# The second operand stage of a hybrid block turned without its norm: 1/rms at the gate's slabs and at down1's output, and operand pieces in other banks

**Profiler page.** How to read it: one execution, slowest core, us unless ns; L and a number is a source line. 1 busy time by engine, 2 the same in 40 slices (tenths; PEclk the granted TensorE clock), 3 DMA queues, 4 the chain that set the end, 5 groups by cost and what they waited for, 6 DMA issues and landing times.

```text
span 1277.0 us, 19283 instructions
## 1 busy us (share of the span) xinstructions
PE 1244.6 (97%) x7697; PEld 1097.6 (86%) x7697; DVE 853.7 (67%) x1328; ACT 581.0 (45%) x926; POOL 101.9 (8%) x101
## 2 busy tenths in 40 slices
PE   6999999999999999999999999999999999999997
PEld 6897999988888888887787998888788997999986
DVE  5886888797787777753424876357877676555544
ACT  6746545445622223222324752246345645444533
POOL 2040001100000000001100013001430000000000
PEclk9999999999999999999999999999999999999999
DMA  8444577776375568862342442333233553655562
GB/s 326 139 149 154 195 246 241 239 246 204 127 229 191 193 240 292 290 213 100 99 148 74 149 157 93 98 116 116 86 97 109 188 173 126 199 182 182 183 196 83
DMA packets 59752, 219.27 MB, mean 172 GB/s; under 512 B 6844, under 2 KB 7136, under 8 KB 58896
## 3 DMA queue, kind: packets, MB, share of 16 engines
q1 hardware_dynamic: 56736, 205.42, 49.2%
q0 software_dynamic: 2352, 11.76, 2.6%
q10 hardware_dynamic: 576, 0.88, 0.2%
HBM read 216.95 MB, written 1.07 MB: 171 GB/s over the span
## 4 chain that ended last, share of the span: by engine, by line
PE 86%; DVE 6%; ACT 5%; issue 2%; DMA 1%; POOL 0%; DVEq 0%; ACTq 0%
PE ps L2104 19%; PE ps L2106 18%; PE ps L2105 18%; PE ps L2152 4%; PE ps L2154 4%; PE ps L2153 4%; PE ps L2163 3%; PE ps L2165 3%; PE ps L2164 3%; ACT hi L697 2%; PE ps L2141 1%; PE ps L2140 1%; PE ps L2142 1%; PE ps L2632 1%; PE ps L2654 1%
## 5 line engine op out<-in xcount | busy, mean ns | idle before, releaser
L1301 DVE TENSOR_TENSOR lo<-raw,hi 128x1024 fp32r<-128x1024 f32 x315 | 389.8, 1238 | 291.2 <-ACT hi L697 290.9
L2104 PE MATMUL ps<-nh,hi 128*128 128x256 f32 (+1 forms) x1776 | 552.6, 311 | 8.3 <-DVE u L1412 2.9
L2106 PE MATMUL ps<-nl,hi 128*128 128x256 f32 (+1 forms) x1776 | 545.4, 307 | 0.0
L2105 PE MATMUL ps<-nh,lo 128*128 128x256 f32 (+1 forms) x1776 | 545.3, 307 | 0.0
L697 ACT ACTIVATE hi<-raw 128x1024 fp32r<-128x1024 f32 x315 | 332.7, 1057 | 448.2 <-PE ps L2106 248.4
L2104 PEld LDWEIGHTS ps<-nh,hi 128*128 128x128 f32 x1776 | 340.2, 192 | 38.8 <-issue 19.1
L2105 PEld LDWEIGHTS ps<-nh,lo 128*128 128x128 f32 x1776 | 340.4, 192 | 16.2 <-issue 1.0
L2106 PEld LDWEIGHTS ps<-nl,hi 128*128 128x128 f32 x1776 | 340.3, 192 | 15.4
L711 ACT ACTIVATE sg<-ps 128x256 f32<-128x256 f32 (+1 forms) x66 | 30.1, 456 | 132.1 <-PE ps L2106 132.0
L1288 DVE SCALAR_TENSOR_TENSOR raw<-raw,cvec 128x1024 f32<-128x1024 f32 x72 | 86.8, 1222 | 1.4
L1313 DVE TENSOR_TENSOR sg<-sg,ps 128x256 f32<-128x256 f32 (+1 forms) x66 | 33.6, 509 | 59.8 <-PE ps L2106 59.8
(11 more groups left out here) (373 smaller groups left out, 1318.4 us busy)
## 6 DMA issues: line engine op xcount, KB each, us to landing
raw<-in_up SPq DMA_DIRECT2D x132, 512.0 KB, 4.0
raw<-in_in SPq DMA_DIRECT2D x86, 512.0 KB, 3.5
raw<-in_w_ada SPq DMA_DIRECT2D x72, 512.0 KB, 4.6
raw<-in_down SPq DMA_DIRECT2D x66, 512.0 KB, 3.7
raw<-in_out SPq DMA_DIRECT2D x8, 512.0 KB, 3.7
raw<-in_hy_out SPq DMA_DIRECT2D x8, 512.0 KB, 3.8
raw<-in_da_out SPq DMA_DIRECT2D x8, 512.0 KB, 4.2
raw<-in_o SPq DMA_DIRECT2D x8, 512.0 KB, 3.5
```

Source lines behind the costliest of these rows:

```text
L1301: dve.tensor_tensor(lo[:, h, 0:w], raw[:, r, 0:w], hi[:, h, 0:w].bitcast(F32), ALU.subtract).then_inc(lo_done, 1)
L2104: mm(o, hi[:, h, wk], x_hi, start=first, stop=False)
L2105: mm(o, lo[:, h, wk], x_hi, start=False, stop=False)
L2106: return mm(o, hi[:, h, wk], x_lo, start=False, stop=last)
```

**Starting point.**

- median of 3 runs: 1277.33 us (1277.33 to 1279.48)
- the profiled execution: 1278.81 us, span 1277.0 us, mean granted clock 0.997
- PE busy: 1244.6 us, 97%
- DVE busy: 853.7 us, 67%
- ACT busy: 581.0 us, 45%
- POOL busy: 101.9 us, 8%
- HBM read: 216.95 MB, 171 GB/s over the span

**Task.**

```
x = x + mixed @ w_out                        # stage out1
h = x * rsqrt(mean(x*x) + eps) * norm_ffn    # the norm, per token
gate, up = split(h @ w_gate_up)              # stage up1, 2 x 2816 columns
x = x + (silu(gate) * up) @ w_down           # stage down1
...                                          # block 2: up2, down2, ..., o2
h = (x * 1/rms * gain) + shift               # before up3
```

**Patch.** It has three parts.

1. **The operand of up1 is turned without 1/rms.** `turned_rows` is a plain transpose of `xgr` by the identity, without `diag`. It no longer waits for root and inverse. The last piece's square, its root, and both `diag` come after the operand's remainders and after the splits of up1's slabs 1 and 2.
2. **1/rms comes in later.** After slab 1 of up1 TensorE multiplies ones by `diag` (2 products of 128 columns), which gives 1/rms of all tokens along the free axis, and VectorE copies it to `rinv`. At each gate slab VectorE multiplies the bank by `rinv` into `sg`, and ScalarE's silu runs in place on `sg`. That is 22 operations of 128x256 on DVE that were not there. At an up slab VectorE waits for the silu (`gate_open`). At down1's output `taken_normed` multiplies the bank by the per-token column while adding it to `xr`.
3. **Pieces into free banks.** Pieces 4 and 5 go into banks 3 and 2, which the stage in front has left, in both places; the order of the pieces for up1 changes; before up3 all six shifts are issued ahead of the turns.

Beside these a semaphore at `yrg` in the first mixer is replaced by another with the same wait.

The tables of the pieces (bank, first k, number of k, token block):

```diff
-PIECES = ((4, 0, 4, 0), (5, 4, 4, 0), (6, 0, 2, 1), (7, 2, 2, 1), (4, 4, 2, 1), (5, 6, 2, 1))
+PIECES = {"ffn1": ((4, 0, 4, 0), (6, 0, 2, 1), (7, 2, 2, 1), (5, 4, 4, 0), (3, 4, 2, 1), (2, 6, 2, 1)),
+          "pre3": ((4, 0, 4, 0), (5, 4, 4, 0), (6, 0, 2, 1), (7, 2, 2, 1), (3, 4, 2, 1), (2, 6, 2, 1))}
+PIECES_OF_PAIR = {"ffn1": (2, 3, 5, 6), "pre3": (3, 4, 5, 6)}
```

In `up(x)` of ScalarE:

```diff
-                if x.j % 2 == 0:
+                if x.name == "up1" and x.j % 2 == 0:
+                    act.wait_ge(bank_free[x.bank], x.use + 1)
+                    act.activation(sg[:, q % 2, 0:T], sg[:, q % 2, 0:T], ACT.Silu).then_inc(sem("gate_open"), 1)
+                    split(x.s + HL)
+                elif x.j % 2 == 0:
```

ScalarE between out1 and up1:

```diff
+            square1(0)
+            square1(1)
+            root1(0)
+            square1(2)
+            split(x.s - 1 + HL)
+            pieces_rounded("ffn1", None)
             split(x.s + HL)
+            square1(3)
+            root1(1)
```

In `up(x)` of VectorE, and the new helper for down1's output:

```diff
+                if x.name == "up1" and x.j % 2 == 0:
+                    dve.wait_ge(slab_used, x.s + 1)
+                    dve.tensor_tensor(sg[:, q % 2, 0:T], got(x), rinv[:, :], ALU.mult).then_inc(bank_free[x.bank], 1)
                 if x.j % 2:
                     g = st[x.name][x.j - 1]
-                    dve.wait_ge(bank_free[g.bank], g.use + 1)
+                    if x.name == "up1":
+                        dve.wait_ge(sem("gate_open"), q + 1)
+                    else:
+                        dve.wait_ge(bank_free[g.bank], g.use + 1)
...
+            def taken_normed(x, b):
+                bank_done(x, b, 3)
+                dve.scalar_tensor_tensor(piece(xr, b), ps[:, b, :], small[:, INV1 + b // 2:INV1 + b // 2 + 1],
+                                         piece(xr, b), ALU.mult, ALU.add).then_inc(bank_free[b], 1)
```

VectorE between out1 and up1:

```diff
             taken(x, 2, 0)
+            times_row(x, 2, xgr, row_ffn)
+            taken(x, 3, 0)
+            times_row(x, 3, xgr, row_ffn)
             row_inverse("ffn1", 0, ROOT1, INV1)
+            piece_remainders("ffn1")
+            split(x.s - 1 + HL)
+            part("ffn1", SQ1 + 2, 3, PART1 + 1)
+            split(x.s + HL)
             diagonal("ffn1", 1, 0, INV1)
-            taken(x, 3, 0)
-            part("ffn1", SQ1 + 2, 3, PART1 + 1)
-            times_row(x, 2, xgr, row_ffn)
-            times_row(x, 3, xgr, row_ffn)
             row_inverse("ffn1", 1, ROOT1 + 1, INV1 + 1)
             diagonal("ffn1", 2, 1, INV1 + 1)
-            piece_remainders("ffn1")
-            split(x.s - 1 + HL)
-            split(x.s + HL)
+            dve.wait_ge(sem("stat"), since("stat", "ffn1") + 1)
+            after(step(dve.tensor_copy(rinv[:, :], ps[:, 7, 0:T])))
```

TensorE:

```diff
+            def turned_rows(n):
+                bank, k0, kn, tt = PIECES["ffn1"][n]
+                rows_ready(n, "ffn1", since("xg", "ffn1"), 0)
+                for j in range(kn):
+                    o = pe.transpose(ps[:, bank, j * P:j * P + P], xgr[:, tt, (k0 + j) * P:(k0 + j) * P + P], ident)
+                o.then_inc(sem("piece_made"), 1)
...
             for x in fed(st["up1"], "ffn1"):
+                if x.j == 1:
+                    pe.wait_ge(sem("diag_ready"), 2)
+                    for tt in range(2):
+                        o = mm(ps[:, 7, tt * P:tt * P + P], cc("ones", P), diag[:, tt, :], start=True, stop=True)
+                    o.then_inc(sem("stat"), 1)
...
-            for n in range(4):
+            for n in (0, 1, 2, 3, 5, 4):
                 shifts(n)
             for n in range(6):
-                if n >= 4:
-                    shifts(n)
-                turned_by("pre3", n, xgr, 2, since("xg", "rows2"), 4, True)
+                turned_by(n)
```

More of the change, by code:

```diff
@@ L118 @@
     "acc": dict(mix1=6, ffn1=2, pre2c=7, pre2x=4, post2=8, rows2=4, rows3=2),
[L119 removed]
+    "stat": dict(mix1=1, ffn1=1, pre2c=1),
     "root": dict(mix1=1, ffn1=2, pre2c=1, pre2x=4, post2=8, rows2=4, rows3=2),
@@ L754, in pieces_rounded @@
             def pieces_rounded(m, between):
-                for n, (bank, k0, kn, tt) in enumerate(PIECES):
+                for n, (bank, k0, kn, tt) in enumerate(PIECES[m]):
                     act.wait_ge(sem("piece_made"), since("piece_made", m) + n + 1)
@@ L761, in pieces_rounded @@
                        .then_inc(sem("nh"), 1)
-                    if n == 1:
+                    if between and n == 1:
                         between()
@@ L1553, in _ @@
                     dve.wait_ge(sem("yroot_ready"), 1)
-                    dve.reciprocal(yrg[:, :, :], yroot[:, :, :]).then_inc(sem("yrg_ready"), 1)
-                    dve.wait_ge(sem("yrg_ready"), 1)
+                    after(step(dve.reciprocal(yrg[:, :, :], yroot[:, :, :])))
                     dve.wait_ge(sem("gated_ready"), 1)
@@ L1653, in _ @@
             dve.wait_ge(sem("rows_landed"), 48)
-            taken(x, 0, 3)
-            taken(x, 1, 3)
-            taken(x, 2, 3)
+            taken_normed(x, 0)
+            taken_normed(x, 1)
+            taken_normed(x, 2)
             times_row(x, 2, xgf, row_final)
-            taken(x, 3, 3)
+            taken_normed(x, 3)
             split(x.s - 1 + HL)
@@ L2215, in hidden_ready, with rows_ready @@
                 return lambda k: pe.wait_ge(sem("hl_done"), PAIRS[name] + k + 1)
-            def turned_by(m, n, src, diags, gains, pooled, shift):
-                bank, k0, kn, tt = PIECES[n]
-                pe.wait_ge(sem("diag_ready"), diags + tt + 1)
+            def rows_ready(n, m, gains, pooled):
+                bank, k0, kn, tt = PIECES[m][n]
                 if tt:
@@ L2225, in turned_by @@
                     pe.wait_ge(sem("xg_pool"), pooled + k0 // 4 + 1)
-                if not shift and n >= 4:
-                    pe.wait_ge(sem("nl"), since("nl", m) + n - 3)
+            def turned_rows(n):
[4 more added lines that the diff above has]
+                o.then_inc(sem("piece_made"), 1)
+            def turned_by(n):
+                bank, k0, kn, tt = PIECES["pre3"][n]
+                pe.wait_ge(sem("diag_ready"), 2 + tt + 1)
+                rows_ready(n, "pre3", since("xg", "rows2"), 4)
                 for j in range(kn):
                     k = k0 + j
-                    o = mm(ps[:, bank, j * P:j * P + P], src[:, tt, k * P:k * P + P], diag[:, tt, :],
-                           start=not shift, stop=not shift or j == kn - 1)
+                    o = mm(ps[:, bank, j * P:j * P + P], xgr[:, tt, k * P:k * P + P], diag[:, tt, :],
+                           start=False, stop=j == kn - 1)
                 o.then_inc(sem("piece_made"), 1)
@@ L2462, in _ @@
             pe.wait_ge(sem("pt_copied"), 3)
-            for n in range(len(PIECES)):
-                turned_by("ffn1", n, xgr, 0, since("xg", "ffn1"), 0, False)
-            for x in fed(st["up1"], "ffn1"):
+            last = st["out1"][-1]
+            for n, (bank, k0, kn, tt) in enumerate(PIECES["ffn1"]):
+                if bank < 4:
+                    pe.wait_ge(bank_free[bank], last.uses[bank] + 1)
+                turned_rows(n)
+            for x in fed(st["up1"], "ffn1"):
+                if x.j == 1:
[3 more added lines that the diff above has]
+                    o.then_inc(sem("stat"), 1)
                 if x.j == 40:
@@ L2732, in shifts @@
             def shifts(n):
-                bank, k0, kn, tt = PIECES[n]
-                if n >= 4:
-                    pe.wait_ge(sem("nl"), since("nl", "pre3") + n - 3)
+                bank, k0, kn, tt = PIECES["pre3"][n]
+                if bank < 4:
+                    pe.wait_ge(bank_free[bank], st["o2"][-1].uses[bank] + 1)
                 mm(ps[:, bank, 0:kn * P].rearrange("p (k n) -> p k n", k=kn), ident,
```

10 lines of the change are left out of this document (4 added, 6 removed).

**After the run.** The kernel needs nearly the same time, 0.35% more.

The changed kernel takes **1283.28 us** (median of five runs, 1281.93 to 1284.45), beside 1277.36 (1277.33 to 1280.22) for the kernel before on the same chip. The ratio is 1.0035, with a 95% interval of 1.0025 to 1.0046: slower by 4.5 us, 3.2 to 5.9. The forecast was 1280.8 us, that is, slower by 3.4.

The account below looks back on a forecast made before the run. TensorE, busy 97% of the span, was taken as the bound. Out1 to the end of up1 +3.9 us and the gap before up3 -0.5 sum to +3.4; against the median 1277.33, 1280.8 us, range 1278.0 to 1284.8.

Parts of the forecast that it names:

- The gap out1 to up1: Between out1 and up1: plain transposes without the wait for `diag` let up1 start sooner; gain 1.6 us.
- The collision: Between out1 and up1: GpSimd's product holds up `times_row` of bank 2, 0.64 us alone, to end at about 129.54.
- The start of up1: First slabs of up1: two products with ones cost 0.5 us; slab 3's late `lo` costs 0.9, counted in the chain.
- the next term: The term for up1 as a chain of DVE and ScalarE, said to contain the 0.9 us already.
- up1 as a chain of DVE and ScalarE: In up1 until the chunks end: DVE with hand-overs takes 17.78 us per six slabs, PE 17.28; longer by 0.5.
- the hand-over: Even slabs of up1: DVE's multiplication, ScalarE's silu and `hi`, then DVE's `lo`; 1.80 us from multiplication's start to `lo`.
- GpSimd's additions: Seven in up1: two cost 0.53 us each, five delay the next `lo` by 0.1 or less; 1.2 taken.
- down1: In down1, `taken_normed` becomes a scalar_tensor_tensor, four times; counted as 0, with 0.3 us as the upper end.
- The gap before up3: Between o2 and up3: shifts hide in the wait for `diag`, last pieces come sooner; gain 0.5 us, 0.3 to 0.6.
- A: In up1: DVE keeps ahead of PE and only the first stall remains; -0.7, 1276.6 us; chance 16%.
- B: Longer chain through silu on SBUF, GpSimd's additions or `times_row` held longer; +6 to +8, 1283.5 to 1285.5 us; chance 13%.
- C: TensorE's clock falls at the gap out1 to up1, worth 1.7 us of products; 1282.5 us; chance 5%.

Follow-up runs that it names:

- the multiplication alone: Kernel before plus only VectorE's multiplication of up1's even slabs, with silu in place behind it: 1283.61 us beside 1278.97, ratio 1.0035.
- the banks alone: Kernel before with only the last two operand pieces moved to banks 3 and 2 and their shifts: 1279.22 us beside 1278.82, ratio 1.0003.
- the reordered one: Changed kernel with ScalarE making `hi` ahead of silu at up1's even slabs: 1277.0 us beside 1278.82 for the kernel before, ratio 0.9985.

**Why the prediction was right, and where its sizes were off.**

- **The gap out1 to up1: right.** -1.81 against -1.6. The collision stood where it was forecast: `times_row` of bank 2 took 1.42 in place of 0.64 and ended 0.54 after GpSimd's product. The first remainder starts at 129.63, 2.3 after the end of out1; the forecast had 2.4.

```profile
125.22 2.55 POOL L564 TENSOR_TENSOR xgr<-xr,row_ffn 128x512 f32<-128x512 f32 x2 [46.23 <-DVE xr L1377]
...
126.89 1.42 DVE L1390 TENSOR_TENSOR xgr<-xr,row_ffn 128x512 f32<-128x512 f32 x1
...
128.37 1.09 PE L2263 MATMUL ps<-con,xgr 128*128 128x128 f32 x8 [0.44 <-DVE xgr L1390]
...
130.78 0.36 PE L2135 MATMUL ps<-nh,hi 128*128 128x256 f32 x1 [0.36 <-DVE nl L1404]
```

- **The start of up1: right.** First multiplication 6.94 us after slab 0 began, forecast 6.95; slab 3 waited 0.77, forecast 0.9; the statistic 0.43, forecast 0.47. The diagonals were there 4.36 us after slab 0 began (forecast 4.8), so the cover was 1.47 us and not 0.9. The text priced a late start at 0.9 us, "already a part of the next term". As the multiplication alone showed, 2.8 us of that next term are the late start.
- **up1 as a chain of DVE and ScalarE: right in mechanism, and the order of the hand-over is shown to be its cause.** A cycle of six slabs takes 17.80, forecast 17.78, PE's is 17.28. The hand-over is 1.85, forecast 1.80. The stalls are fewer than the text's "two or three slabs of every six": until GpSimd's additions begin, one slab in six waits; three do in the cycles with additions. ScalarE's step from silu to `hi` is 0.32 (155.04 to 155.36) with silu on SBUF, 0.28 from the bank. The sum took that difference as 0.02, nothing. The estimate from the Trainium skill's figures (VectorE: DVE Perf Modes, the TRN2 errata) was 0.04, and the trace agrees with it.
- **The step that was mis-sized: GpSimd's additions.** The prediction gave two of them 0.53 each and said that five "meet a `lo` already running and delay the next by 0.1 or less", 1.2 in all. Those five cost 0.21 each: one 0.21, then twice 0.54 + 0.21 + 0.21, makes 2.1, and the run without six of them gave back 1.89. That is 0.9 of the 1.2 us by which up1 came out longer than forecast (6.72 against 5.5). The other 0.3 is the chain itself: from the first multiplication to the end of slab 39's `lo` it is 110.1 us in that run, 109.9 without its one collision, and the forecast had 109.6. What failed is that an addition that starts during a `lo` was thought to run beside it. It waits, and so it is still there when the next `lo` (or the first pass over a chunk) comes.
- **down1: right,** 0.1 less, not 0.3 more. (The text lets DVE gain "about 1.1 us in each pair" there; by its own steps it is 5.76 - 2.95 - 1.82 = 0.99. Nothing hangs on it.) **The gap before up3: right,** -0.46 against -0.5, and due to the banks with the shifts issued ahead, as the run with the banks alone showed.
- **The total.** The stretches sum to +4.34 where the forecast had +3.4: up1 came out 1.2 us longer, the gap in front of it 0.2 shorter. The median came out 2.5 over the 1280.8 forecast. The other 1.5 comes with the two medians, which differ by 5.9 us, more than the stretches (4.34) and the middle of the interval (4.5) give; it lies within the scatter of the program's start.
- **The rivals.** *A* (DVE keeps ahead) failed in the kernel as made and is what the reordered one does. *B* (longer chain) had the right direction and the wrong size: all seven additions cost DVE time, but 2.1 us together and not 7 x 0.53 = 3.7. *C* (the clock falls at the gap) did not happen: granted clock 1.00 in the gap and behind it, with 16 transposes, busy for 2.3 us, in 3.46 us. The Trainium skill's remark that transposes don't count as activity (TensorE: Matmul & The Clock Gate, Part 4) did not show itself there. The fall itself exists all the same: it followed the stalls of 2.1 and 3.6 us in up1, and behind the first it cost the 1.7 us that the rival was priced at.

**What to carry to other kernels.**

An engine at 80% can be the bound when it waits for another engine that waits for it. In such a loop add the steps along the loop, over one period of the pattern, and compare with the engine that should be the bound; busy shares don't show it. A row like `[1.43 <-ACT hi]` on the late engine shows it only together with what the helper itself waits for: `ACT sg <- DVE sg` here, where the kernel before, with 1.53 us in the same place, had `ACT sg <- PE ps`. The cure is often one line of order: let the helper do first what needs nothing from the loop. And when work is moved from in front of a stage to behind its first tile, ask what chain starts with it: it saved 1.8 us here and cost 2.8 as long as the chain had no slack.

**What was not expected of the hardware.**

- A single wait of TensorE of 2.1 us between dense products was followed, 1.5 us after its end, by 3.4 us at a granted clock of 0.50, so it cost 3.8. The gap of 3.5 us in front of the same stage, in which three groups of transposes leave it idle for 0.45 us at a time at most, had no such consequence in any of the eight profiled executions that have it. What in the gap spared it was not tried.
- A GpSimd addition of 128x256 takes 0.60 us of its own, but was 0.89 to 1.67 long: it waits for the VectorE operation with two operands in SBUF that is running, and then holds up the next such operation if that begins before the addition has ended.
- The granted clock between 34 and 40 us was 0.72 in one execution and 1.00 in another of programs that are the same up to there, and the end of out1, with all that follows, lay within 2.9 us. So a difference of 1 us can be read from stretches here, and not from single times.
